# A two-layer hybrid block on one core: attention of a tile in two parts, modulation slabs moved into the gap between the expert stages, and 4 KB modulation rows spread by TensorE

**Profile.** One profiled execution on the slowest core, in us unless ns is written; L12 is line 12 of the kernel. 1 busy time (PEld: TensorE's weight loads), 2 busy tenths in 40 slices (PEclk: granted clock), 3 DMA queues, 4 the chain that ended last, 5 costly groups with the idle time before them and its releaser, 6 DMA issues.

```text
span 2807.3 us, 35637 instructions
## 1 busy us (share of the span) xinstructions
PE 2051.4 (73%) x10936; PEld 929.8 (33%) x10936; DVE 1788.1 (64%) x4248; ACT 679.9 (24%) x1775; POOL 1694.1 (60%) x1611
## 2 busy tenths in 40 slices
PE   4997797876888776676666687767787667666765
PEld 1564563442333442232221154214543312121210
DVE  3332678765877757878876555642378567576673
ACT  1111212431444212322221211112143112221221
POOL 1001466676667656667666787771076577777775
PEclk9998899787787886786776799868777767676766
DMA  8678799999999999999999999993399999999997
GB/s 290 214 289 311 283 394 388 328 352 385 365 337 368 353 395 357 362 379 368 348 368 369 409 398 397 403 406 125 120 332 367 352 403 402 382 395 405 399 394 279
DMA packets 340756, 980.58 MB, mean 349 GB/s; under 512 B 35454, under 2 KB 131712, under 8 KB 334040
## 3 DMA queue, kind: packets, MB, share of 16 engines
q0 software_dynamic: 228096, 855.74, 79.2%
q1 hardware_dynamic: 112472, 122.56, 13.0%
HBM read 975.76 MB, written 2.42 MB: 348 GB/s over the span
## 4 chain that ended last, share of the span: by engine, by line
PE 28%; DMA 23%; DVE 22%; issue 18%; POOL 7%; ACT 1%; DVEq 1%; SPq 0%; POOLq 0%; ACTq 0%
DMA t_rows<-peer_u,t_idx 9%; PE bank L1032 8%; DMA t_rows<-peer_v,t_idx 8%; DVE t_rows L1558 6%; PE bank L1002 4%; PE bank L875 4%; POOL t_rows L1233 3%; POOL t_rows L1243 3%; PE bank L987 3%; DMA t_ring<-w_out 2%; PE bank L971 2%; PE bank L945 2%; PE bank L803 2%; DMA t_room_m<-mod_scr 1%; PE bank L846 1%
## 5 line engine op out<-in xcount | busy, mean ns | idle before, releaser
L1032 PE MATMUL bank<-t_rows,t_diag 64*64 64x512 f32 x6144 | 1088.6, 800 | 529.5 <-DMA t_rows<-peer_v,t_idx 420.1
L1558 DVE SCALAR_TENSOR_TENSOR t_rows<-t_rows,t_area_y 128x1024 f32<-128x1024 f32 x768 | 941.9, 1226 | 403.7 <-DMA t_rows<-peer_u,t_idx 380.8
L1233 POOL DMA_INDIRECT t_rows<-peer_u,t_idx x768 | 828.5, 1079 | 430.2 <-issue 206.7
L1243 POOL DMA_INDIRECT t_rows<-peer_v,t_idx x768 | 820.7, 1069 | 299.0 <-issue 215.2
L1032 PEld LDWEIGHTS bank<-t_rows,t_diag 64*64 64x64 f32 x6144 | 202.5, 161 | 1180.8 <-DMA t_rows<-peer_v,t_idx 916.6
L1186 ACT ACTIVATE t_diag<-t_ident,t_wgt 128x64 f32<-128x64 f32 x768 | 244.9, 339 | 647.3 <-DVE t_wgt L1568 544.0
L1002 PEld LDWEIGHTS bank<-t_h2T,t_ring 128*128 128x128 f32 x1280 | 192.6, 218 | 81.6 <-issue 70.9
L1002 PE MATMUL bank<-t_h2T,t_ring 128*128 128x128 f32 (+1 forms) x1280 | 217.4, 330 | 2.6 <-DMA t_ring<-peer_wq 1.7
L875 PE MATMUL bank<-t_hT,t_ring 128*128 128x256 f32 (+1 forms) x816 | 181.8, 378 | 6.2 <-issue 2.0
L1199 POOL DMA_DIRECT2D t_rows<-w_mod x48 | 26.1, 545 | 238.8 <-PE bank L846 233.3
L1171 ACT ACTIVATE t_gel<-t_dots 128x4 f32<-128x4 f32 x192 | 39.3, 205 | 537.8 <-DVE t_rows L1558 535.5
(11 more groups left out here) (233 smaller groups left out, 1653.0 us busy)
## 6 DMA issues: line engine op xcount, KB each, us to landing
t_rows<-w_mod POOLq DMA_DIRECT2D x48, 1024.0 KB, 7.8
t_ring<-peer_wq SPq DMA_DIRECT2D x40, 1024.0 KB, 16.5
t_ring<-w_in SPq DMA_DIRECT2D x33, 1024.0 KB, 16.6
t_ring<-w_out SPq DMA_DIRECT2D x20, 1024.0 KB, 10.7
t_rows<-peer_u,t_idx POOLq DMA_INDIRECT x768
t_rows<-peer_v,t_idx POOLq DMA_INDIRECT x768
t_room_m<-mod_scr SPq DMA_DIRECT2D x18, 512.0 KB, 9.7
t_gate<-mod_scr SPq DMA_DIRECT2D x6, 512.0 KB, 6.8
```

The source lines that it names most:

```text
L1032: last = nc.tensor.matmul(sum_bank[r][64 * c:64 * c + 64, :], diag[tok, n % DIAGS, :], v_rows[n % V_ROWS][tok, c * 512:(c + 1) * 512], sta ...
L1233: pool.indirect_dma_start(u_rows[n % U_ROWS], None, A["peer_u"], bass.IndirectOffsetOnAxis(idx[:, t, h, j:j + 1], 0)) \
L1243: pool.indirect_dma_start(v_rows[n % V_ROWS], None, A["peer_v"], bass.IndirectOffsetOnAxis(idx[:, t, h, j:j + 1], 0)) \
L1558: done(V.scalar_tensor_tensor(out=u_rows[n % U_ROWS], in0=u_rows[n % U_ROWS], scalar=1.0, in1=area_y[:, t, :], op0=ALU.mult, op1=ALU.mult, ...
```

**Starting point.**

| row of the profile's page | count, size | us |
|---|---|---|
| t_rows<-w_mod (slab loads) | 48 of 1024 KB | 7.8 median to landing |
| PE bank L846 (products of slabs) | 384 matmuls | 59.0 busy |
| t_room_m<-mod_scr (broadcast rows) | 18 of 512 KB | 9.7 median to landing |
| t_gate<-mod_scr (broadcast rows) | 6 of 512 KB | 6.8 median to landing |
| t_ring<-w_out | 20 of 1024 KB | 10.7 median to landing |

**Computes.**

```python
for li in range(2):
    need_ctx = li < 1
    mod  = split(silu(c)     @ w_mod[li] + b_mod[li], 6)     # w_mod[li] is 1024 x 6144
    modc = split(silu(c_ctx) @ w_mod[li] + b_mod[li], 6)
    h, hc = rmsnorm(x) * (1 + mod[1]) + mod[0], rmsnorm(xc) * (1 + modc[1]) + modc[0]
    # three mixers on one input projection: Hyena long convolution, 8-head
    # windowed attention with sink logits (+-128 tokens and the context),
    # 4-head differential attention (all tokens and the context)
    y, yc = token_mixer(h, hc, ...)                          # concat(mixers) @ w_out
    x  = x + mod[2] * y
    h2 = rmsnorm(x) * (1 + mod[4]) + mod[3]
    # (the context rows xc take the same two steps, in layer 0 only)
    # expert part, for chunks of 128 tokens: 8 heads, each picks 16 of 16,384
    idx, gate = product_key_topk(h2 @ wq, keys)
    act = gelu(einsum('thkd,td->thk', u[idx], h2))
    out = einsum('thk,thkd->td', gate * act, v[idx])
    x = x + mod[5] * out
return rmsnorm(x, final_g)
```

**Change tried.**

1. Slabs. The last 16 of the 48 `w_mod` slabs (of layer 1: gate, shift, scale and the expert gate) are loaded and multiplied in the gap; the keys of layer 1 are loaded there too.
2. Two-part attention. For layer 1, tile 0, scores, softmax and products over the first three key tiles (0, 1, 2) are done at the end of the first segment (items 81 to 123 of its last tile); in the gap only key tile 3 is added, four maps to a PSUM bank, and the two partial results are combined by their maxima and sums.
3. `w_out` by rows. For single tiles the projection takes 256 rows of `w_out` for all 1024 columns at a time (`wk`), in the order in which the mixers finish: windowed attention, Hyena, differential attention. Two banks hold the sum. In the first stage three of these four steps stand inside the attention's second half.
4. Rows in the expert stages. Nine broadcast loads of the first segment and three of the second come as 4 KB and are spread by a TensorE product with a row of ones and a ScalarE copy (`br`); of the `gate5` loads two come so (`bg`) and two are dropped, since the next tile uses the same row. In the first stage and in the gap the broadcasts stay with the DMA.

```diff
+MODS_EARLY = 4 if MODS_BETWEEN else 6
...
+MIX_BLOCKS = [(2, 3, 4, 5), (0, 1), (6, 7)]
...
+MAPS_OF = [(0, 1, 2, 3), (4, 5, 6, 7), (8, 12), (9, 13), (10, 14), (11, 15)]
...
+GATE_BY_PE = (1, 3)
+GATE_OF = [0, 1, 1, 3, 4, 4]
...
+def in_two(l, t):
+
+    return (l, t) == (1, 0)
...
+def key_range(l, t):
+    return (256, 512) if t >= 2 else (0, 384) if in_two(l, t) else (0, 512)
...
+def row_units(l, ts):
+
+    s = ts[0] // 2
+    return [("lb", l, ts, s, "gate1", 0), ("lb", l, ts, s, "b2", 2), ("lb", l, ts, s, "a2", 1)]
...
+def spread_rows(rows):
+
+    return [("br",) + u[1:] + (half,) for u in rows for half in range(2)]
...
+def mix_units(l, t):
+
+    ts = (t,)
+    return [("yT", l, ts, t, 0), ("wk", l, ts, 1, t), ("wk", l, ts, 2, t)], \
+        [("yT", l, ts, t, 1), ("wk", l, ts, 0, t)], [("yT", l, ts, t, 2), ("wk", l, ts, 3, t)]
...
-    mods = mod_units(0, 1) + mod_units(0, 2) + mod_units(1, 0) + [("co", 1)] + mod_units(1, 1) + mod_units(1, 2)
...
-    out += woven(hy[0:6], f0[2] + f0[3], mods[0:6]) + [("lm",)]
-    out += woven(qkv[0:4], hy[6:12] + f1[2] + f1[3], mods[6:10]) + [("ldk", 0), ("ldr",)]
-    out += woven(qkv[4:], hy[12:], mods[10:18]) + [("ldx",), ("ldg", 0)]
-    out += woven(at, [("rr",), ("rt", 0), ("rt", 1)], mods[18:30])
-    out += woven(o[0:9], mods[30:34])
-    return out + woven(o[9:] + hd[0:3], mods[34:]) + norm_units(0, LAT)[0:6] + hd[3:]
+    early, middle, late = mix_units(0, 2)
+    hd = head_units(0, (2,), 0)
+    cut = at.index(("tw", 0, 2)) + 1
+    mods = mod_units(0, 1) + mod_units(0, 2) + mod_units(1, 0) + [("co", 1)]
...
+    share = [n * k // 28 for k in (0, 6, 10, 18, 24, 28)] if MODS_BETWEEN else [0, 6, 10, 18, 26, 34]
+    out += woven(hy[0:6], f0[2] + f0[3], mods[0:share[1]]) + [("lm",)]
+    out += woven(qkv[0:4], hy[6:12] + f1[2] + f1[3], mods[share[1]:share[2]]) + [("ldk", 0), ("ldr",)]
+    out += woven(qkv[4:], hy[12:], mods[share[2]:share[3]]) + [("ldx",), ("ldg", 0)]
+    out += woven(at[:cut], [("rr",), ("rt", 0), ("rt", 1)], mods[share[3]:share[4]])
+    out += woven(at[cut:-2], early + middle, mods[share[4]:share[5]]) + at[-2:] + row_units(0, (2,)) + late
+    fin = finish_units(0, 2)
+    return out + woven(fin[0:3], mods[share[5]:]) + fin[3:] + hd[0:3] + norm_units(0, LAT)[0:6] + hd[3:]
...
+                 (row_units(0, (0,)), 95.1, 95.1), (spread_rows(row_units(0, (0,))), 99.1, 105.1), (at[-1:], 95, 95), (mix, 96.5, 106.5), (fin[0:1], 107.5, 107.5),
...
+    for q in (1, 3):
+        out += [(q * T + ADD_AT + 1.5, ("ldg", q))] + [(q * T + ADD_AT + 6 + half, ("bg", q, half)) for half in range(2)]
...
-    hy = hyena_units(1, LAT)
...
+                 (qkv_units(1, LAT), 26, 50), (hy[0:6], 50.5, 62), (hy[6:12], 62.5, 65), (hy[12:14], 67.5, 69.5),
+                 (hy[14:15], 72, 72), (hy[15:17], 74.5, 76.5), (hy[17:18], 79, 79), (at, 81, 123))
...
-    return norm_units(1, (3,)) + kv_units(1, (3,)) + attention_units(1, 0) + out_units(1, (0,)) + [("ldg", 4)] + \
-        head_units(1, (0,), 0)
...
+    l, t, ts = 1, 0, (0,)
+    K0, V0, K1, K2, V1 = kv_units(1, (3,))
+    norm, hd, fin, row = norm_units(1, (3,)), head_units(l, ts, 0), finish_units(l, t), row_units(l, ts)
+    early, middle, late = mix_units(l, t)
+    s4, p4, v8 = [[(k, l, t, n) for n in range(len(MAPS_OF))] for k in ("s4", "p4", "v8")]
+    m1, m2 = (mod_units(1, 1), mod_units(1, 2)) if MODS_BETWEEN else ([], [])
+    return [("gl",), ("ldk", 1)] + norm + m1[0:2] + [K0] + m1[2:4] + [V0, s4[0]] + m1[4:5] +         [K1, s4[1], ("sk", l, t)] + m1[5:6] + [K2, p4[0], s4[2], s4[3]] + m1[6:7] + [p4[1], V1, s4[4], s4[5]] + m1[7:] +         [("sd", l, t), v8[0], ("tw", l, t), p4[2]] + m2[0:1] + [p4[3]] + m2[1:2] + early[0:2] +         [v8[1], ("t1", l, t)] + m2[2:3] + early[2:] + m2[3:4] + middle + m2[4:5] + [("t2", l, t)] + m2[5:6] +         row[0:2] + late + m2[6:] + row[2:] + fin +         [("ldg", 4)] + hd
 
...
-    out += timed(4 * T, (at[:-2], 1, 40), (at[-2:-1], 40.5, 40.5), (at[-1:], 43, 43), (o[0:3], 43.1, 43.1),
-                 (o[3:5], 45, 46), (o[5:9], 49, 60), (o[9:10], 61, 61), (o[10:11], 63.5, 63.5), (o[11:12], 66, 66),
...
+                 (spread_rows(row_units(1, (1,))), 47.6, 54),
...
+                        sp.dma_start(gate5[0:1, :], scr_part(l, t // 2, "gate5")).then_inc(gate5_in, 16)
...
+                    wait_spilled(sp, l, 2 if what == "a2" else 1)
+                    if by_pe(u):
+                        sp.dma_start(m_row[row][0:1, :], scr_part(l, s, what)).then_inc(bc_in[row], 16)
...
+                    late = MODS_BETWEEN and which >= 4
+                    if kk == 0:
+                        wait_some(pe, rows_ready, which)
+                        if late:
+                            pe.wait_ge(acc_out, 16)
+                            pe.wait_ge(c_late_ready, 1)
...
+                        row = gate5
+                    pe.wait_ge(zeroed, 1)
+                    ps = open_group(u)
+                    close(nc.tensor.matmul(ps[:, :], ones[0:1, :], row[0:1, half * 512:(half + 1) * 512],
+                                           start=True, stop=True))
...
+                elif kind == "s4":
+                    _, l, t, g = u
+                    wait_taken(pe, ("K", l, (3,), 0 if g < 2 else 2))
+                    ps = open_group(u)
+                    for n, h in enumerate(MAPS_OF[g]):
+                        hm = h - WA_HEADS
+                        if g < 2:
+                            part, b, kb = slice(64 * (h // 4), 64 * (h // 4) + 64), h % 4, 0
+                        else:
+                            part, b, kb = slice(32 * (hm % 4), 32 * (hm % 4) + 32), 4 + hm // 4, 1 + hm // 4
+                        last = nc.tensor.matmul(ps[:, n * P:(n + 1) * P], qT[part, 0, b, t * P:(t + 1) * P],
+                                                kT[part, kb, 384:512], start=True, stop=True)
...
+                elif kind == "p4":
+                    _, l, t, g = u
+                    wait_taken(pe, ("s4", l, t, g if g < 2 else 5))
+                    ps = open_group(u)
...
+                elif kind == "v8":
+                    _, l, t, w = u
+                    wait_taken(pe, ("V", l, (3,), w))
+                    wait_taken(pe, ("p4", l, t, 2 * w + 1))
+                    ps = open_group(u)
+                    for n in range(8):
+                        col = 64 * (n // 4) if w == 0 else P + 64 * (n // 2)
+                        last = nc.tensor.matmul(ps[:, n * 64:(n + 1) * 64], pT_buf[:, n // 4, n % 4 * P:(n % 4 + 1) * P],
+                                                v_sb[:, 3, col:col + 64], start=True, stop=True)
+                    close(last)
                 elif kind == "pv":
...
+                elif kind == "wk":
+                    _, l, ts, j, t = u
+                    part = {1: 0, 2: 0, 0: 1, 3: 2}[j]
+                    if j == 1:
+                        pe.wait_ge(wa_taken, TAKEN_WA["tw", l, t])
+                        if mix_bank(l, t, 1) is da_bank:
+                            pe.wait_ge(da_taken, TAKEN_DA["t1", l, t])
+                        elif l == 1:
+                            pe.wait_ge(acc_out, 16)
+                    wait_taken(pe, ("yT", l, ts, t, part))
+                    w = weights(u)
+                    for half in range(2):
+                        for kk in range(2):
+                            last = nc.tensor.matmul(mix_bank(l, t, half)[:, :], hT[:, 2 * j + kk, 0:P],
+                                                    w[:, kk, half * 512:(half + 1) * 512],
+                                                    start=j == 1 and kk == 0, stop=j == 3 and kk == 1)
+                        if j == 3 and half == 0:
+                            last.then_inc(mix_half, 1)
...
+                elif kind in ("br", "bg"):
+                    half = u[-1]
+                    row = m_row[u[5]] if kind == "br" else gate5
+                    wait_group(act, u)
+                    freed(nc.scalar.activation(row[:, half * 512:(half + 1) * 512], at(u)[:, :], ACT.Copy))
...
+                elif kind == "gl" and MODS_BETWEEN:
+                    pool.wait_ge(dot_done, SEGMENTS[0][1])
+                    pool.wait_ge(mod_used, 8 * MODS_EARLY)
+                    for n in range(3):
+                        load_slab(8 * MODS_EARLY + n)
+                    pool.wait_ge(v_used, SEGMENTS[0][1])
+                    load_slab(8 * MODS_EARLY + 3)
...
                     row = mod_row[n % 2]
-                    ins = V.tensor_tensor(row, sum_bank[n % 2][:, :], bmod[:, l, r, :], ALU.add)
...
+                elif kind == "tw" and in_two(u[1], u[2]):
+                    _, l, t = u
+                    add, mix = csum[:, 0:WA_HEADS], csum[:, WA_HEADS:MAPS]
+                    dve.wait_ge(sink_exp, SINKS["sk", l, t])
+                    wait_taken(dve, ("s4", l, t, 1))
+                    done(V.tensor_tensor(add, shrink[:, 0:WA_HEADS], lsum[:, 0:WA_HEADS], ALU.mult))
```

(84 more changed lines are left out.)

291 lines of the change are left out of this document (213 added, 78 removed), and 2 rows, old and new, of the table COST.

**Forecast.** DMA engines were taken to bound the two expert segments, a serial chain the rest. Savings of 16 (first stage), 10 (segments) and 14 (gap) make 40 us, so 2773 us, with hidden dips 2768; range 2736 to 2796.

**After the run.** The kernel now needs 1.6% less time.

The changed kernel takes 2765.16 us in the median of ten runs (2750.61 to 2785.7), against 2810.09 us for the kernel before in the same series: a ratio of 0.9836, interval 0.9804 to 0.9869. 2768 us had been predicted. The profiled execution took 2757.82 us, its span is 2756.0 us.

A forecast was written before the change was run, and what follows sets the result against it.

The forecast's parts named there:

- First stage, predicted 16 us off: First stage: losing 16 slabs, with 20 us of products for 48, less projection steps moved in, takes off 16 us.
- First segment, 16 us off for 12 broadcast loads and 15 us on for the attention: First expert segment: 12 loads of 0.5 MB go at 1.3 us each, the last tile's attention comes in; these cancel.
- the extra 0.36 us: First segment: each of 42 items beside the attention takes 0.36 us more, 15 us in all.
- Second segment, 5 us off for four broadcast loads, up to 10 in both with the dips: Second segment: 4 loads go, 5 us off; dips around loads may give more in both segments, 10 us in all.
- the DMA's bytes set the pace everywhere: Two expert segments: DMA engines set the pace, 2.5 us per item at 406 GB/s, 2.86 us in an attention stretch.
- Gap, 14 us off: Gap between last weighted sum and restarting gather: about 113 us expected for 127, 14 us off.
- The attention's term: Gap: its 49 us of attention shrink to about 15.
- The slabs' term: Gap: 16 slabs come in, 20 us of products and 16.8 MB beside keys and weights.
- a longer tail: Gap's end: the last slab's row must be stored, read back and applied before top 16 can begin.
- the rival that made the kernel slower: Gap: slabs arrive 9 us apiece, it grows 20 us, segment attention costs 30: 2825 us; chance of slower 0.05.

**Why the prediction was right, and where its steps missed.**

The prediction was 2768 us for a measured 2765 us. The main cause of the gain is the attention taken out of the gap, about half of the 45 us: with it put back alone the kernel took 2787.5 us, 22 us more, as the gap grew from 103.2 to 137.6 us and the first segment gave back 8 us. With the slabs back in front as well it took 2800.6 us, close to the 2810 us of the kernel before. The other parts are smaller, and some steps of the sum were right only in their total, so that the total came within 3 us is in part luck.

**First stage, predicted 16 us off.** The two traces say 20.4 us, and with all slabs put back in front the stage took 301.6 us again, 20.2 us longer. The mechanism was right: 16 slab products leave TensorE, and two waits of 9.05 and 9.91 us for slabs near the end are gone. The size is uncertain by more than the miss. Four other kernels with the same 32 slabs in front took 287.8 to 290.9 us to the first gather, so the profiled 281.4 us is the lucky one. The mean of all five is 287.4 us, that of the three kernels with 48 slabs 303.5 us (301.6 to 307.1), and the difference is 16 us.

**First segment, 16 us off for 12 broadcast loads and 15 us on for the attention.** Right in the sum; both terms look too large, but the same code took 1603.9 and 1611.7 us for this segment in two kernels, so neither is known to better than 8 us. With the broadcast loads put back the segment took 13.1 us longer, 1.1 us for each 0.5 MB. With the attention taken out it took 8.4 us less, and a kernel with the attention in it ran as fast once (1603.9 us). The mis-sized term is the extra 0.36 us that the prediction gave each of the 42 items beside the attention. It was taken from a stretch of the second segment at 351 GB/s and set against 406 GB/s of an undisturbed one, and that stretch held 32 products for the queries of the expert part too (5.6 us of TensorE). In its new place the attention ran at 359 and 378 GB/s from 1760 to 1840 us, and at 408 and 373 GB/s in the same windows of a kernel with the same code there.

**Second segment, 5 us off for four broadcast loads, up to 10 in both with the dips.** The number was nearly right (9.7 us) and the reason wrong. With the four loads put back the segment was no longer than without them (756.8 against 759.7 us). The step that failed is that the DMA's bytes set the pace everywhere. At the output projection TensorE had waited 15.0 us for the last 1 MB load of `w_out`, which took 26.4 us to land, and weighted sums and gathers stood behind it. The prediction did not see this wait. The projection by rows, with its new order of steps and its 4 KB packets, removes it: with that tile's projection by columns again, TensorE waited 14.2 us and the segment took 15.8 us more. With the 4 KB packets of the `w_out` loads cut to 1 KB, in the same order, the kernel took 2780.9 us, 15.7 us more, and a load in the first segment took 26.4 us and held TensorE for 14.9 us.

How a load of small packets comes to be late shows when the packets of each queue are counted in the traces. In the kernel before, from 2185 to 2210 us, the queue of the weight loads put through 2,090 packets of 1 KB, and the queue of the gathers 1,883 of 4 KB and 239 of 4 bytes. That is one for one in number, but 86 GB/s against 309 GB/s. In the changed kernel, from 605 to 610 us, `w_out` came in 251 packets of 4 KB beside 234 of 4 KB and 32 of 4 bytes of the gathers: again about one for one, and now 206 GB/s against 192 GB/s. So while both queues were full here, a load's share of the bytes went by the size of its packets.

In the Trainium skill, "DMA: Bandwidth & Descriptors", section "Queues, rings and completion order", it says that "each SDMA engine round-robins between the queue rows it has work for, at *packet* granularity: it drains a whole packet (≈9-17 descriptors typical, spec ceiling ≤64) from one row's ring before switching." The trace agrees that the queues take turns, with 2,090 packets beside 2,122; whether one packet of the trace is one packet of the page is not shown here.

**Gap, 14 us off; measured 21.** The attention's term was right beside the slabs: 49 us were to shrink to about 15, and putting it back added 34.4 us. (With the slabs in front it was worth 40.9 us, 130.9 against 90.0.) The slabs' term was too large. Taking 20 us of products and a longer tail for them, the prediction left only 14 us of gain. With the slabs out of the gap it was just 13.2 us shorter. The chain holds no wait for a slab: the DMA moves 371 GB/s during the first 67 us, where it had moved 48 GB/s before. The products fill times in which TensorE would have waited for the softmax: 13.0 us of them stand in the chain, yet from the last weighted sum to the request for the gate row it takes 57.8 us with the slabs and 50.9 us without. The feared slab waits of 9 us, the rival that made the kernel slower, did not appear. What the gap lost instead is a wait of 8.33 us for the gate row, issued late behind a `peer_wq` load, and 5.2 us for storing the last modulation row and reading it back. The kernel with the slabs in front still has a 6.34 us wait for its gate row and reads the last row in 3.82 us, so most of these are not the slabs' doing. The wait for a row that does not come from the late slabs is a cost of the rest of the change, and the prediction's sum had it at nothing: with both slabs and attention put back the gap took 130.9 us, 6.4 us more than in the kernel before, and its chain waited 7.05 us for a row of modulation where that of the kernel before waited for none.

**What moving the slabs is worth** depends on what else stands in the gap. They cost 13.2 us there beside the short attention and 6.7 us beside the whole one. Without this move the change would have lost about 6 of its 45 us, which is less than the interval of the comparison.

What stays open: the first segment's 22 us with 1 KB packets, of which only 12 are placed and some are scatter; why the second segment with its projection by columns took 775.5 us and not the 769.4 us of the kernel before; and the stages' own scatter of some 8 us, which hides whether the attention in the first segment costs 0 or 8 us.

**What to carry to other kernels.**

In a gap between two pipelines that is a serial chain, split the work by what it depends on: only one of four key tiles needed the last sum, and doing the other three ahead took 34 us from the chain. Loads moved into such a gap are cheap as long as something else waits there, and they get dearer as the gap is shortened (6.7 us beside the whole attention, 13.2 us beside the short one), so the two changes are worth less together than one by one. Where a weight load shares the DMA with large gathers, look at its time to landing and at what the in-order engine does meanwhile. A layout of long runs can matter as much as the bytes that one saves elsewhere: here 1 KB packets in place of 4 KB cost 15.7 us, and the 16 broadcast loads of 0.5 MB, put back, 11.8 us.

**What the runs showed of the hardware.**

While two full queues share the DMA, they put through about equally many packets, of 1 KB or of 4 KB alike: 2,090 of 1 KB beside 1,883 of 4 KB and 239 of 4 bytes, which is 86 GB/s against 309 GB/s. Twelve broadcasts of a 4 KB row to 128 partitions (0.5 MB written each) cost the first segment 13.1 us in one pair of traces, 1.1 us each, with 8 us of scatter on the sum; four in the second segment cost nothing that shows. A 1 MB load in 1 KB packets beside gathers took 26.4 to 27.6 us to land in three kernels (before, and with the packets or the columns put back). The time to the first gather scattered between 281.4 and 290.9 us over kernels whose work ahead of it is the same apart from packet size; in the one that took 290.9 us, 3 us of it arose at a load of filter weights that held the first 37 us (27.74 us against 24.98).

```profile
9.31 27.74 DMA t_kT<-hy_w
```
